# A 64-step neighbourhood attention loop with its steps regrouped in pairs on three engines

**Profiler page.** The page is one execution under the profiler, slowest core; times in us unless marked ns, Lnnn a source line. Parts: engine busy times, 40 slices in busy tenths (PEclk is TensorE's granted clock), DMA queues, the critical chain, the costliest instruction groups (busy, mean ns, idle before and its releaser), DMA issues.

```text
span 1816.6 us, 23096 instructions
## 1 busy us (share of the span) xinstructions
PE 1731.4 (95%) x9106; PEld 1464.1 (81%) x9106; DVE 981.3 (54%) x1232; ACT 607.2 (33%) x786; POOL 465.5 (26%) x327
## 2 busy tenths in 40 slices
PE   7999999999986999999998999989999899999998
PEld 6888888788975788888887888878787688888887
DVE  4345554656568666347435545437886555434543
ACT  4243432434432232122223323215655333213330
POOL 3000000000039999899500000016663000000000
PEclk8999999999997899999988999988999899999999
DMA  8312134233233344666422112230100323342332
GB/s 257 94 47 69 47 93 139 93 107 126 90 119 117 93 138 140 184 196 185 117 64 86 47 48 88 97 113 27 45 27 24 93 70 92 96 120 74 100 88 78
DMA packets 227579, 178.48 MB, mean 98 GB/s; under 512 B 5971, under 2 KB 217278, under 8 KB 227502
## 3 DMA queue, kind: packets, MB, share of 16 engines
q1 hardware_dynamic: 218206, 142.74, 26.6%
q0 software_dynamic: 8576, 32.23, 5.4%
q10 hardware_dynamic: 720, 2.41, 0.4%
HBM read 171.37 MB, written 9.13 MB: 99 GB/s over the span
## 4 chain that ended last, share of the span: by engine, by line
PE 82%; POOL 7%; DVE 5%; ACT 3%; issue 3%; DMA 1%; DVEq 0%; ACTq 0%; POOLq 0%
PE ps L1444 26%; PE ps L1446 25%; PE ps L1445 25%; POOL mod_tmp L1949 2%; POOL sc L2014 2%; DVE w_lo L911 2%; PE ps L1581 1%; POOL mod_tmp L1953 1%; PE ps L1856 1%; POOL mod_tmp L1955 1%; ACT w_hi L536 1%; PE ps L1518 1%; PE ps L1783 1%; POOL mod_acc L1957 1%; ACT vt_h L844 1%
## 5 line engine op out<-in xcount | busy, mean ns | idle before, releaser
L1444 PE MATMUL ps<-h_hi,w_hi 128*128 128x512 f32 x1376 | 545.7, 397 | 20.6 <-DVE h_lo L920 9.9
L1445 PE MATMUL ps<-h_lo,w_hi 128*128 128x512 f32 x1376 | 540.5, 393 | 0.0
L1446 PE MATMUL ps<-h_hi,w_lo 128*128 128x512 f32 x1376 | 540.1, 393 | 0.0
L911 DVE TENSOR_TENSOR w_lo<-w_raw,w_hi 128x2048 fp32r<-128x2048 f32 (+1 forms) x136 | 345.7, 2542 | 111.5 <-ACT w_hi L536 111.3
L1444 PEld LDWEIGHTS ps<-h_hi,w_hi 128*128 128x128 f32 x1376 | 261.6, 190 | 78.3 <-DVE w_lo L911 9.3
L536 ACT ACTIVATE w_hi<-w_raw 128x2048 fp32r<-128x2048 f32 (+1 forms) x136 | 242.4, 1782 | 191.6 <-PE ps L1446 163.8
L1446 PEld LDWEIGHTS ps<-h_hi,w_lo 128*128 128x128 f32 x1376 | 261.2, 190 | 55.8
L1445 PEld LDWEIGHTS ps<-h_lo,w_hi 128*128 128x128 f32 x1376 | 261.9, 190 | 52.8
L1945 POOL DMA_DIRECT2D mod_raw<-in_l_w_mod x24 | 21.9, 914 | 505.9 <-DVE h_lo L920 493.7
L1444 PE MATMUL ps<-a_hi,w_hi 128*128 128x512 f32 x352 | 139.2, 395 | 0.9 <-DVE w_lo L911 0.9
L1445 PE MATMUL ps<-a_lo,w_hi 128*128 128x512 f32 x352 | 138.6, 394 | 0.0
(11 more groups left out here) (287 smaller groups left out, 2820.9 us busy)
## 6 DMA issues: line engine op xcount, KB each, us to landing
mod_raw<-in_l_w_mod POOLq DMA_DIRECT2D x24, 1024.0 KB, 6.2
w_raw<-in_w_ffn_in SPq DMA_DIRECT2D x44, 512.0 KB, 4.9
w_raw<-in_l_ffn_w_up SPq DMA_DIRECT2D x44, 512.0 KB, 4.5
w_raw<-in_w_in SPq DMA_DIRECT2D x40, 512.0 KB, 5.0
w_raw<-in_l_na_w_qkv SPq DMA_DIRECT2D x24, 512.0 KB, 4.5
w_raw<-in_w_mem_kv SPq DMA_DIRECT2D x16, 512.0 KB, 4.0
w_raw<-in_w_ffn_out SPq DMA_DIRECT2D x16, 384.0 KB, 3.6
w_raw<-in_l_ffn_w_down SPq DMA_DIRECT2D x16, 384.0 KB, 3.5
```

What stands on the lines that cost most here:

```text
L911: v.tensor_tensor(wlo[s][:, 0:size], raw[s][:, 0:size], whi[s][:, 0:size].bitcast(F32), ALU.subtract).then_inc(w_lo, 1)
L1444: mm(o, w_h, x_h, start=first, stop=False, **kw)
L1445: mm(o, w_h, x_l, start=False, stop=False, **kw)
L1446: return mm(o, w_l, x_h, start=False, stop=last, **kw)
```

**Starting point.**

| what | value |
|---|---|
| measured time, median of 3 (lowest, highest) | 1820.62 us (1820.19, 1822.03) |
| profiled execution: its own time, its span | 1818.18 us, 1816.6 us |
| granted TensorE clock, mean of the span | 0.966 |
| first exponential of the attention to the last (starts) | 1215.2 to 1384.3 us |
| granted clock in 1223 to 1240 us, and from 1240 us on | 0.62, 1.00 |
| busy in 1300 to 1320 us: PE, PEld, DVE, ACT, POOL | 18.77, 15.78, 17.38, 12.62, 13.28 us of 20 |

**Reference program.**

```python
def neighbourhood_attention(q, k, v, k_ctx, v_ctx, rpb):
    ...
    def one_row(args):
        ...
        s_loc = jnp.einsum('bqhd,biqjhd->bhqij', q_row, k_win) * scale + jnp.transpose(bias, (0, 2, 1, 3))[None]
        s_ctx = jnp.einsum('bqhd,bkhd->bhqk', q_row, k_ctx) * scale
        s = jnp.concatenate([s_loc.reshape(B, H, GRID_W, kh * kw), s_ctx], axis=-1)
        p = jax.nn.softmax(s.astype(jnp.float32), axis=-1).astype(v.dtype)
        p_loc = p[..., :kh * kw].reshape(B, H, GRID_W, kh, kw)
        return (jnp.einsum('bhqij,biqjhd->bqhd', p_loc, v_win)
                + jnp.einsum('bhqk,bkhd->bqhd', p[..., kh * kw:], v_ctx))
    ...
```

**Modification.** TensorE takes two steps at once: transposes g and g + 1, then a round of the next values, scores g + 4 and g + 5, values g and g + 1. ScalarE copies the high parts of g and g + 1, then takes the exponentials g + 4 and g + 5 (before: the exponential g + 2 ahead of the copy g), then the round of the next values. VectorE subtracts for g and g + 1, then does the maxima of g + 4 and g + 5, one reciprocal, then the round of the next values. The three rounds now fall in the pairs that start at steps 2, 4 and 6 of the eight. Nothing is added to or left out of the arithmetic, and the buffers are the same. The code of GpSimd is not touched.

```diff
--- before.py
+++ after.py
@@ -342,7 +342,6 @@
                              unit=i - 1, round=12 + 2 * (i - 5))]
             return []
 
-        NA_V_STEPS = (3, 5, 6)
         span = [0, 8, 24, 32]
 
         def grid(x):
@@ -851,20 +850,22 @@
                                bank(6)[0:64, :].rearrange("p (t r c) -> p t r c", t=4, r=8), ACT.Copy).then_inc(no_hi, 1)
 
             def na_pair(a, buf, first=False, last=False):
-                for st in range(8):
+                for st in range(0, 8, 2):
                     g = 8 * a + st
-                    if not (last and st + 2 >= 8):
-                        na_exp(g + 2, (st + 2) % 4)
-                    act.wait_ge(np_ps, g + 1)
-                    act.activation(np_hi[:, st % 2, :], bank(4 + st % 2), ACT.Copy).then_inc(np_h, 1)
                     if st % 4 == 0 and not (first and st == 0):
                         na_out(a if st else a - 1, 0 if st else 1, 2 * a + (1 if st else 0))
-                    if st in NA_V_STEPS and not last:
-                        r = NA_V_STEPS.index(st)
+                    for m in range(2):
+                        act.wait_ge(np_ps, g + (m + 1))
+                        act.activation(np_hi[:, m, :], bank(4 + m), ACT.Copy).then_inc(np_h, 1)
+                    for m in range(2):
+                        if not (last and st + 4 >= 8):
+                            na_exp(g + (4 + m), (st + m) % 4)
+                    if st and not last:
+                        r = st // 2 - 1
                         na_v(1 - buf, r, 3 * (a + 1) + r + 1)
             act.preload_act_table(ACT.Exp)
-            na_exp(0, 0)
-            na_exp(1, 1)
+            for g in range(4):
+                na_exp(g, g)
             for r in range(3):
                 na_v(0, r, r + 1)
             na_pair(0, 0, first=True)
@@ -1353,19 +1354,21 @@
                                 ALU.subtract).then_inc(no_lo, 1)
 
             def na_pair(a, buf, first=False, last=False):
-                for st in range(8):
+                for st in range(0, 8, 2):
                     g = 8 * a + st
-                    if not (last and st + 1 >= 8):
-                        na_den_step(g + 1, (st + 1) % 4)
                     if not (last and st + 3 >= 8):
-                        head = (st + 3) // 4
-                        na_max_step_in(a, st + 3, head % 2)
-                    dve.wait_ge(np_h, g + 1)
-                    low(np_lo[:, st % 2, :], bank(4 + st % 2), np_hi[:, st % 2, :]).then_inc(np_l, 1)
+                        na_den_step(g + 3, (st + 3) % 4)
                     if st % 4 == 0 and not (first and st == 0):
                         na_out(a if st else a - 1, 0 if st else 1, 2 * a + (1 if st else 0))
-                    if st in NA_V_STEPS and not last:
-                        r = NA_V_STEPS.index(st)
+                    for m in range(2):
+                        dve.wait_ge(np_h, g + (m + 1))
+                        low(np_lo[:, m, :], bank(4 + m), np_hi[:, m, :]).then_inc(np_l, 1)
+                    if not (last and st + 4 >= 8):
+                        for m in range(2):
+                            na_max_step_in(a, st + 4 + m, (st // 4 + 1) % 2)
+                        na_den_step(g + 4, st % 4)
+                    if st and not last:
+                        r = st // 2 - 1
                         na_v(1 - buf, r, 3 * (a + 1) + r + 1)
 
             def na_max_step_in(a, st, b):
@@ -1381,9 +1384,10 @@
                 dve.wait_ge(ns_red, g + 1)
                 v.scalar_tensor_tensor(na_nmax[:, tau:tau + 1], na_max[:, tau:tau + 1], -1.0, na_nmax_c[:, tau:tau + 1],
                                        ALU.mult, ALU.min).then_inc(ns_max, 1)
-            for st in range(3):
+            for st in range(4):
                 na_max_step_in(0, st, 0)
-            na_den_step(0, 0)
+            for g in range(3):
+                na_den_step(g, g)
 
             dve.wait_ge(vp_in[0], 16)
             for tau in range(TT):
@@ -1890,16 +1894,17 @@
                 na_scores(g)
             for r in range(3):
                 na_v(0, r)
-            for g in range(4 * NA_HEADS):
+            for g in range(0, 4 * NA_HEADS, 2):
+                a, st = divmod(g, 8)
                 na_transpose(g)
+                na_transpose(g + 1)
+                if st and a + 1 < NA_HEADS // 2:
+                    na_v(a + 1, st // 2 - 1)
                 if g + 4 < 4 * NA_HEADS:
                     na_scores(g + 4)
-                if g:
-                    na_values(g - 1)
-                a, st = divmod(g, 8)
-                if st in NA_V_STEPS and a + 1 < NA_HEADS // 2:
-                    na_v(a + 1, NA_V_STEPS.index(st))
-            na_values(4 * NA_HEADS - 1)
+                    na_scores(g + 5)
+                na_values(g)
+                na_values(g + 1)
 
             pair_layer("na_o", q_hi, q_lo, arrive=lambda k: pe.wait_ge(no_lo, 2 * k + 2))
             norm_stats(4, 45)
```

**After the run.** The kernel now needs 0.68% more time.

The changed kernel takes 1832.88 us, the kernel before 1820.97 us in the same comparison: a ratio of 1.0068, with a 95% interval of 1.0058 to 1.0078. One of the ten executions of the changed kernel ran at a granted clock of 0.55 and took 2866 us; the interval rests on the other nine.

What follows compares the result with a forecast made beforehand. No engine fills the time, VectorE comes nearest: 17.3 us of its work plus 5.2 us of loop waits make 22.5 us per eight steps against 20.8. The 1.7 us more, over seven groups 12 us, gives 1833 us, range 1823 to 1842.

Steps and rivals of the forecast that it cites:

- The loop and its size: Between ScalarE and VectorE: VectorE waits once a pair for an exponential, copy and handovers, about 1.3 us, 5.2 us per eight steps.
- VectorE's own work: VectorE's maxima, reciprocals, subtractions and values rounds for eight steps: 17.3 us, with 1.14 us for the maximum of a step.
- The clock: Granted clock in the attention: only the first group, partly at 0.62, was mentioned and left out; no term for a fall.
- The total: Whole kernel: 1.7 us more per eight steps, over seven groups 12 us, giving 1833 us; slower by over 0.2% had chance 0.83.
- The gain from the early transposes: On TensorE, value transposes come before the scores, removing some of VectorE's 3.5 us of waits, such as one of 1.39 us.
- The way to the other side: Exponential and copy covered, VectorE never stops, 17.3 us a group, 7 x 3.5 us saved: about 1796 us; chance of faster 0.11.

**Why the prediction was right, and where its sum was off.**

**The main cause.** The order of the changed kernel makes a loop through two engines that run in program order. VectorE ends its pair with the maximum of step g + 5. ScalarE takes the exponential of that maximum, and only behind it the copy that VectorE needs next. So once in two steps VectorE stands still for an exponential and a copy, 1.05 to 1.26 us at full clock. Moving the exponentials one step back on ScalarE, and the reciprocals with them, and nothing on TensorE, took the kernel from 1832.9 to 1809.8 us, and the eight steps of two heads (a group, below) from 21.5 us at full clock, and 22.9 to 23.3 where the clock fell, to 19.4. Kernels that kept the exponential behind the last maximum kept the wait, with TensorE in single steps too (1833.7 us, groups of 22.3 us).

**The loop and its size: right.** The prediction added four waits of about 1.3 us for eight steps, 5.2 us. The trace of the changed kernel has 5.09 us of waits on VectorE in a group at full clock, 4.9 of them for ScalarE.

**VectorE's own work: 0.9 us too large.** The prediction took 17.3 us of work for eight steps, before and after alike, with 1.14 us for each maximum, and so 3.5 us of waits before. Summed over a whole group, the trace before holds 17.8 us of work, 1.17 for a maximum, and 3.0 us of waits. After the change the work is 16.4 us, and a maximum costs 0.94 (a reciprocal ahead of a wait counts 0.16 instead of 0.07, which takes back a part). So at full clock a group gained 2.1 us of waits and lost 1.4 us of work: 0.7 us more, where the prediction had 1.7. The last instruction of the maximum, which joins the two partial maxima, two SBUF operands of one number for each partition, had a median of 382 ns before and 160 ns after. In the trace before it began while GpSimd was normalising, and ended just after it:

```profile
1301.54 1.04 POOL L2014 TENSOR_TENSOR sc<-sc,small 128x512 f32<-128x512 f32 x1 [1.81 <-DVE small L1339]
...
1302.21 0.39 DVE L1382 SCALAR_TENSOR_TENSOR small<-small 128x1 f32<-128x1 f32 x1
```

GpSimd ends at 1302.58, VectorE at 1302.60. The change puts the reciprocal, which starts the normalising, behind the maxima, and the overlap goes. A price read from the trace before held a wait inside the instruction, which the new order removed. The Trainium skill, page "SBUF — State Buffer", section "Who interferes with whom", says that a VectorE instruction with two SBUF inputs contends with a GpSimd instruction that reads SBUF. The traces agree: 0.38 us beside the normalising, 0.16 without it, and in the kernel with the exponentials moved back, where the second of each pair runs beside it again, 0.16 for the first and 0.33 to 0.39 for the second.

**The clock: left out, and it filled the gap.** At full clock a group came to 21.5 us instead of the predicted 22.5, 0.7 us above the 20.8 of before. Six such groups would be 4 us. In four of the six, however, the granted clock had a mean of 0.87, and each took 2.0 to 2.5 us more than before, which adds 6 us. In a stretch of each of these groups, such as 1305.2 to 1312.0 us, TensorE ran at the lower of its two levels, 0.50 (1.2 GHz). The way it adds time: TensorE's transposes of one values round wait until VectorE has subtracted the round before, which now comes last in VectorE's pair; at full clock that left VectorE waiting 0.19 us a group for TensorE. With the clock down, TensorE's next transposes came 6.1 us after one such round instead of 3.7, and VectorE's waits in a group grew from 5.1 us to between 6.1 and 6.6. With the values round moved early on ScalarE and VectorE that chain is gone, and the kernel takes 1823.5 us, although the loop stays; its clock fell less too (0.92 to 1.00 in the six groups), and the two effects are not separated. Over nine of the ten executions of the changed kernel the clock of the whole span was 0.953 to 0.963 and the time 1838.8 to 1827.2 us, in the main longer where the clock was lower; the kernel before held 0.966 in its profile.

**The total: luck in part.** The prediction multiplied its 1.7 us by seven, 12 us, and came to 1833 us (measured 1832.9). It left out the first and the last of the eight groups, which leaves six, or 10 us. The six groups of the profiled execution, whose span is 14.1 us longer (the medians are 11.9 us apart), did cost 10.4 us more, but 4 of them from the loop at full clock and 6 from the lower clock, where the prediction had no such term. The ends of the attention add the rest: the first group 1.5 us shorter, the last 1.2 longer, and 3.1 us more from the last exponential to the output projection, in which TensorE rested 2.51 us for VectorE and the clock fell once more; these were not taken apart.

**The gain from the early transposes: right in kind, and less than the loss.** The prediction saw that the waits for TensorE's late value transposes would go. They did (1.39 us ahead of one such subtraction before, none for that reason in the six groups after), and the loop's waits took their place: 5.1 us in a group against 3.0.

**The way to the other side.** Had VectorE never stood still, the prediction said 1796 us. The kernel with the exponentials moved back came to 1809.8: its groups of 19.4 us still hold 1.8 to 2.0 us of waits on VectorE, and 17.6 us of work instead of 16.4, since half of its maxima run beside the normalising again.

**What was not foreseen.** TensorE's new order alone, in the kernel before, cost as much as the whole change: 1834.8 us, groups of 22.4 to 22.5 us at full clock. There the next transposes stand behind values that wait for VectorE, and one maximum is too short to cover it. ScalarE's and VectorE's new order alone, with TensorE in single steps, cost as much as well, 1833.7 us. Each half of the change is slow without the other, each for its own loop, and the two losses do not add up; that the second maximum of a pair covers TensorE's loop is argued from the order of the instructions and not tested by itself.

**What stays open.** What exactly brings the granted clock down in the changed kernel's attention. The five falls of its profile came 0.4 to 2.0 us after TensorE had rested 2.0 us for VectorE's values subtraction, which is the one that the loop delays, so the lower clock is likely a second cost of the loop. The kernel with the exponentials moved back has the same order on TensorE, rests there of at most 0.61 us, and kept 1.00 in all six groups. But one rest of 2.02 us had no fall behind it, and the kernel with TensorE's new order alone, whose longest rests were 0.94 us, had one fall, at 1368.0 us, while the one with ScalarE's and VectorE's new order alone rested up to 1.30 us and had none. No run changed the rests alone.

**What to carry to other kernels.**

When steps are taken in groups, look at the last instruction of a group on one engine and at what the next engine has queued behind the work that needs it: if the first engine's next operand stands there, both engines wait once a group. Take the dependent work one step later, so that it runs beside the group's remaining work; here that was worth 23 us and changed no arithmetic. A duration read from a trace can hold a wait for another engine, so before it goes into a sum, see what ran beside it.

**What the runs showed of the hardware.**

A VectorE instruction that joins two SBUF operands of one number for each partition took 0.16 us, and 0.38 (0.6 when it began earlier in the normalising) while GpSimd ran its 1.04 us product over 512 columns; it ended within 0.02 us of the end of that product. VectorE's subtractions from PSUM did not get longer beside GpSimd: 0.66 to 0.69 us beside it and away from it. And eight steps in which VectorE sets the pace were still 1.4 to 1.8 us longer than 21.5 us where the mean granted clock was 0.87: TensorE's part of the loop, from a values round to the next transposes, took 6.1 us instead of 3.7, longer than VectorE's work beside it. In the changed kernel the clock fell behind rests of TensorE of 2.0 us, although TensorE was busy for 20.0 to 20.7 us of each of these groups of 22.9 to 23.3 us.
